# One stage for the up and down GEMM of each MLP, rounded products first in a first tile, and attention scores from three rounded products

### What is the reference?

```python
def squared_relu_mlp(h, w1, w2):                       # mlp0, mlp1: 1024 -> 4096 -> 1024
    return jnp.square(jax.nn.relu(h @ w1)) @ w2

def _conv_ffn(h, w_up, conv_w, conv_b, w_down):        # ffn0, ffn1: 1024 -> 2 * 2816 -> 1024
    gate, val = jnp.split(h @ w_up, 2, axis=-1)
    return (jax.nn.silu(_dwconv3(gate, conv_w, conv_b)) * val) @ w_down

def one(qblk):                                         # 16 heads, 96 features, 512 queries, 768 keys
    s = jnp.einsum('bqhd,bkhd->bhqk', qblk, k, preferred_element_type=jnp.float32) * scale
    p = jax.nn.softmax(s, axis=-1).astype(v.dtype)
    return jnp.einsum('bhqk,bkhv->bqhv', p, v)
```

### What does the change do?

There are three parts. First, `mlp_stages` and `ffn_stages` become `mlp_stage` and `ffn_stage`, each one stage for both GEMMs; the code of the down GEMM moves into a class `RowsGemm`, which `residual_gemm_stage` uses too. The first one or two chunks of the hidden tiles are rounded before the last tiles of the up GEMM are done (`begin_high`, `begin_low`). The first chunk of the down GEMM takes its banks in an order that begins with free ones, waits for each of the others alone (`freed`), and does all products with the high part ahead of those with the low part. Second, tile 0 of every up-type GEMM (`multiply_tiles`) does its products with the rounded activations for all k, and only then those with the low part. Third, the exact scores of the attention become three rounded products; GpSimd makes the low part of k, VectorE that of q, the row of the maximum moves into the rounded tensors, and the staging of heads has two slots in place of four.

```diff
 def multiply_tiles(self, pe, g, streams, drained, norm, beside=None, among=None):
+                bank = banks[at % len(banks)][:, 0:high.shape[-1]]
+                if isinstance(n, int) and n == 0:
+                    for k in range(g.kt):
+                        pe.wait_ge(norm.rounded, norm.rounded_of(s, k))
+                        pe.matmul(bank, wl[:, k, :], high[:, k, :], start=k == 0, stop=False)
+                        pe.matmul(bank, wh[:, k, :], high[:, k, :], start=False, stop=False)
+                    for k in range(g.kt):
+                        pe.wait_ge(norm.parts_ready, s * KD + k + 1)
+                        last = pe.matmul(bank, wh[:, k, :], low[:, k, :], start=False, stop=k == g.kt - 1)
+                    continue
                 for k in range(g.kt):
-                    if isinstance(n, int) and n == 0:
-                        pe.wait_ge(norm.parts_ready, s * KD + k + 1)
...
+class RowsGemm:
...
+    def begin_high(self, act, hidden_ready):
+        for n in range(self.begun):
+            act.wait_ge(hidden_ready, (n + 1) * self.kc)
+            self.round_high(act, n, n, n)
+    def scalar(self, act, ready=None):
...
+            def chunk(n, at, turn):
+                if at >= 2:
+                    act.wait_ge(core.chunk_done, n + (g.c0 - 1))
+                if at == 0 and not g.ahead:
+                    core.split_high(act, g, n, at, turn)
+                if at == 1 and self.begun:
+                    act.wait_ge(core.chunk_done, g.c0)
+                if at == self.begun and ready:
+                    ready()
+                if at >= self.begun:
+                    self.round_high(act, n, at, n - lo)
+                if at:
+                    core.split_high(act, g, n, at, turn)
...
+    def tensor(self, pe, freed=None, order=range(8)):
...
+                if first and not p:
...
+                    pe.wait_ge(act_high, 1)
+                    for b, bank, outs, cols in sums:
+                        if freed:
+                            freed(pe, b)
+                        for kk in range(KC):
+                            pe.matmul(bank, wl[:, kk, outs], high[0][:, kk, cols], start=kk == 0, stop=False)
+                            pe.matmul(bank, wh[:, kk, outs], high[0][:, kk, cols], start=False, stop=False)
+                    pe.wait_ge(act_low, 1)
+                    for b, bank, outs, cols in sums:
+                        for kk in range(KC):
+                            m = pe.matmul(bank, wh[:, kk, outs], low[0][:, kk, cols], start=False, stop=False)
+                    m.then_inc(core.chunk_done, 1)
+                    return
...
-def mlp_stages(core, name, up, down, gain, among=None):
+def mlp_stage(core, name, up, down, gain, among=None):
+    LAST = 2
...
+            def _(act):
+                core.split_high_all(act, up, norm, among, lambda: rows.begin_high(act, hidden_ready))
+                rows.scalar(act, lambda: act.wait_ge(hidden_ready, up.tiles))
...
+            def _(pe):
+                core.multiply_tiles(pe, up, [(parts, core.ps[0:RING])], up_drained, norm, among=among)
+                def freed(pe, b):
+                    if b < RING:
+                        pe.wait_ge(up_drained, RING + up.tiles - RING + b + 1)
+                rows.tensor(pe, freed, (4, 5, 6, 7, 0, 1, 2, 3))
...
+                rounds(dve, lo, up.tiles - LAST, up.per, tile)
+                rows.begin_low(dve)
+                for n in range(up.tiles - LAST, up.tiles):
+                    tile(n, n, 0)
+                rows.vector(dve)
-        residual_gemm_stage(core, name + "_down", down, [(tiles_of(hid), core.x, T, None)])
...
-def ffn_stages(core, layer, up, down, mod, with_ctx):
+def ffn_stage(core, layer, up, down, mod, with_ctx):
...
+                rows.tensor(pe, freed, (6, 7, 0, 1, 2, 4, 3, 5))
...
+                rows.begin_high(act, hidden_ready)
...
+                        if last and j == PAIRS_TURN - 1:
+                            rows.begin_low(dve)
...
 def mla_attend_stage(core, qn, qr, kn, kr, v, spare, spare_q, spare_sums):
-    SLOTS = 4
+    SLOTS = 2
+    HIGHS = 3
...
                     if n >= SLOTS:
-                        sp.wait_ge(t_sums, (n - SLOTS + 1) * BLOCKS)
+                        sp.wait_ge(q_rest_ready, n - SLOTS + 1)
+                        sp.wait_ge(k_rest_ready, n - SLOTS + 1)
...
+                def rest(n):
+                    pool.wait_ge(rounded, n + 1)
+                    if n >= 2:
+                        pool.wait_ge(t_sums, (n - 1) * BLOCKS)
+                    pool.tensor_tensor(k_rest[:, n % 2, :], ks[:, n % SLOTS, :], k_rounded[0:QK, n % HIGHS, :], ALU.subtract) \
+                        .then_inc(k_rest_ready, 1)
+                rest(0)
                 for n in range(HEADS):
+                    if n + 1 < HEADS:
+                        rest(n + 1)
...
                 def exact(n, x):
                     if x == 0:
-                        pe.wait_ge(row_ready, n + 1)
+                        pe.wait_ge(k_rest_ready, n + 1)
+                        pe.wait_ge(q_rest_ready, n + 1)
                     if n or x >= 2:
                         pe.wait_ge(exped, n * BLOCKS + x - 1)
-                    s = n % SLOTS
-                    pe.matmul(ps[4 + x % 2][:, :], ks[:, s, x * P:(x + 1) * P], qs[:, s, :], start=True, stop=True).then_inc(t_sums, 1)
+                    h, r, at, bank = n % HIGHS, n % 2, slice(x * P, (x + 1) * P), ps[4 + x % 2][:, :]
+                    pe.matmul(bank, k_rest[:, r, at], q_rounded[0:QK, h, :], start=True, stop=False)
+                    pe.matmul(bank, k_rounded[0:QK, h, at], q_rest[:, r, :], start=False, stop=False)
+                    if x == 0:
+                        pe.wait_ge(row_ready, n + 1)
+                    pe.matmul(bank, k_rounded[:, h, at], q_rounded[:, h, :], start=False, stop=True).then_inc(t_sums, 1)
...
+                        if x == 0:
+                            if n >= 2:
+                                dve.wait_ge(t_sums, (n - 1) * BLOCKS)
+                            dve.tensor_tensor(q_rest[:, n % 2, :], qs[:, n % SLOTS, :], q_rounded[0:QK, n % HIGHS, :], ALU.subtract) \
+                               .then_inc(q_rest_ready, 1)
```

More of the change, by code:

```diff
@@ L503, in load_beside, with __init__, signals, round_high @@
         sp.dma_start(dst[:, :] if len(dst.shape) == 2 else dst[:, :, :], src).then_inc(loaded, 16)
+class RowsGemm:
+    SIGNALS = ("act_high", "act_low", "summed", "drained")
+    def __init__(self, core, name, g, streams, ctx, begun=0, spare=None):
+        self.core, self.g, self.streams = core, g, streams
+        self.nt, self.kc, self.per_pass = g.nt, g.kc, g.count // g.passes
+        self.begun = begun
+        self.starts = [sum(s[2] for s in streams[:i]) for i in range(len(streams))]
+        wide = sum(tokens for _, _, tokens, _ in streams)
+        assert len(streams) * self.nt <= 8 and self.per_pass >= 2
+        own = [core.sb(f"{name}_{part}", [P, 1 if spare else 2, self.kc, wide], ctx, F32R) for part in ("high", "low")]
+        self.high, self.low = [[own[x][:, 0, :, :], spare[x] if spare else own[x][:, 1, :, :]] for x in range(2)]
+    def signals(self, sems):
+        self.act_high, self.act_low, self.summed, self.drained = sems
+    def round_high(self, act, n, at, k):
+        for (src, x, tokens, gate), lo in zip(self.streams, self.starts):
+            last = act.activation(self.high[at % 2][:, :, lo:lo + tokens], src(k * self.kc, self.kc), ACT.Copy)
+        last.then_inc(self.act_high, 1)
+    def begin_high(self, act, hidden_ready):
[3 more added lines that the diff above has]
+    def scalar(self, act, ready=None):
+        core, g = self.core, self.g
+        for p in range(g.passes):
+            lo = p * self.per_pass
+            def chunk(n, at, turn):
[11 more added lines that the diff above has]
+                    core.split_high(act, g, n, at, turn)
+            for n in range(lo, lo + 2):
+                chunk(n, n, 0)
+            rounds(act, lo + 2, lo + self.per_pass, RING, chunk)
+        core.split_high_next(act, g)
+    def tensor(self, pe, freed=None, order=range(8)):
+        core, g, NT, KC = self.core, self.g, self.nt, self.kc
+        high, low, act_high, act_low = self.high, self.low, self.act_high, self.act_low
+        for p in range(g.passes):
+            def chunk(n, at, first=False, last=False):
+                wh, wl = core.parts(pe, g, n, at, KC)
+                if first and not p:
+                    sums = [(b, core.ps[b][:, 0:self.streams[b // NT][2]], slice(b % NT * P, (b % NT + 1) * P),
+                             slice(self.starts[b // NT], self.starts[b // NT] + self.streams[b // NT][2]))
+                            for b in order if b < NT * len(self.streams)]
+                    pe.wait_ge(act_high, 1)
[11 more added lines that the diff above has]
+                    return
+                pe.wait_ge(act_low, n + 1)
+                for t in range(NT):
```

(181 more changed lines are left out.)

148 lines of the change are left out of this document (40 added, 108 removed).

### What did one profiled run look like?

The page is one execution under the profiler, slowest core; times in us unless marked ns, Lnnn a source line. Parts: engine busy times, 40 slices in busy tenths (PEclk is TensorE's granted clock), DMA queues, the critical chain, the costliest instruction groups (busy, mean ns, idle before and its releaser), DMA issues. The chain is left out here.

```text
span 3370.0 us, 55335 instructions
## 1 busy us (share of the span) xinstructions
PE 3130.7 (93%) x21614; PEld 2485.4 (74%) x21614; DVE 1629.9 (48%) x2398; ACT 1042.0 (31%) x1587; POOL 1088.8 (32%) x519
## 2 busy tenths in 40 slices
PE   8987888999999989999899999999998989899998
PEld 7845666787878767878577788888887333489987
DVE  7834543421131435411577666555555556467731
ACT  4322322212231533222231342222233334343322
POOL 4422112454434124444222022222232035534433
PEclk9978888999999989999899999999999989999999
DMA  4234334222223112222212011111111021122222
GB/s 145 93 111 162 114 121 158 87 93 90 97 90 117 38 51 87 94 90 97 91 57 76 29 58 66 59 68 62 50 63 60 32 51 44 31 85 90 93 82 86
DMA packets 80203, 275.48 MB, mean 82 GB/s; under 512 B 9500, under 2 KB 12380, under 8 KB 79291
## 3 DMA queue, kind: packets, MB, share of 16 engines
q1 hardware_dynamic: 79771, 273.14, 24.4%
q10 hardware_dynamic: 288, 0.30, 0.0%
HBM read 263.41 MB, written 2.12 MB: 79 GB/s over the span
## 5 line engine op out<-in xcount | busy, mean ns | idle before, releaser
L207 POOL TENSOR_TENSOR weights_low<-weight_ring,weights_high 128x1024 fp32r<-128x1024 f32 x359 | 888.7, 2476 | 1615.0 <-ACT weights_high L201 1615.0
L201 ACT ACTIVATE weights_high<-weight_ring 128x1024 fp32r<-128x1024 f32 x372 | 392.4, 1055 | 854.8 <-PE bank L266 842.0
L264 PE MATMUL bank<-ffn_in_high,weights_low 128*128 128x258 f32 (+2 forms) x1408 | 438.1, 311 | 10.2 <-DVE ffn_in_low L473 6.2
L266 PE MATMUL bank<-ffn_in_high,weights_high 128*128 128x258 f32 (+2 forms) x1408 | 437.9, 311 | 0.0
L265 PE MATMUL bank<-ffn_in_low,weights_high 128*128 128x258 f32 (+2 forms) x1408 | 437.6, 311 | 0.0
L264 PEld LDWEIGHTS bank<-ffn_in_high,weights_low 128*128 128x128 f32 x1408 | 266.8, 189 | 26.4 <-issue 6.8
L265 PEld LDWEIGHTS bank<-ffn_in_low,weights_high 128*128 128x128 f32 x1408 | 267.1, 190 | 14.8
L266 PEld LDWEIGHTS bank<-ffn_in_high,weights_high 128*128 128x128 f32 x1408 | 266.2, 189 | 14.1
L264 PE MATMUL bank<-mlp_down_high,weights_low 128*128 128x512 f32 x512 | 200.9, 392 | 8.3 <-DVE mlp_down_low L573 8.3
L264 PE MATMUL bank<-mlp_in_high,weights_low 128*128 128x512 f32 x512 | 202.5, 396 | 6.2 <-DVE mlp_in_low L473 6.2
L265 PE MATMUL bank<-mlp_in_low,weights_high 128*128 128x512 f32 x512 | 201.0, 393 | 0.0
(11 more groups left out here) (567 smaller groups left out, 6325.5 us busy)
## 6 DMA issues: line engine op xcount, KB each, us to landing
weight_ring<-in_mod SPq DMA_DIRECT2D x96, 512.0 KB, 4.5
weight_ring<-in_ffn_up SPq DMA_DIRECT2D x88, 512.0 KB, 3.4
weight_ring<-in_mlp_up SPq DMA_DIRECT2D x64, 512.0 KB, 3.4
weight_ring<-in_mlp_down SPq DMA_DIRECT2D x64, 512.0 KB, 3.4
weight_ring<-in_ffn_down SPq DMA_DIRECT2D x44, 512.0 KB, 3.5
weight_ring<-in_gdn_in SPq DMA_DIRECT2D x32, 512.0 KB, 3.5
weight_ring<-in_dswa_in SPq DMA_DIRECT2D x27, 512.0 KB, 3.5
weight_ring<-in_fh_in SPq DMA_DIRECT2D x16, 512.0 KB, 3.4
```

The source lines that it names most:

```text
L201: act.activation(self.high[:, (g.s0 + at) % SPLIT, 0:g.floats], raw, ACT.Copy).then_inc(self.high_ready, 1)
L207: pool.tensor_tensor(self.low[:, slot, 0:g.floats], self.ring[:, (g.c0 + at) % RING, 0:g.floats], self.high[:, slot, 0:g.floats], ALU.subt ...
L264: pe.matmul(bank, wl, ah, start=start, stop=False)
L266: return pe.matmul(bank, wh, ah, start=False, stop=stop)
```

### What were the times without the change?

| what | value |
|---|---|
| median of three runs | 3372.61 us (3369.92 to 3381.84) |
| the profiled execution, its own time | 3371.8 us |
| its span | 3370.0 us |
| TensorE matmul busy | 3130.7 us, 93% |
| VectorE busy | 1629.9 us, 48% |
| ScalarE busy | 1042.0 us, 31% |
| GpSimd busy | 1088.8 us, 32% |

### Did it help?

Faster: a run takes 1.2% less time than it did.

| | before | after |
|---|---|---|
| median | 3377.23 us, four runs | 3334.59 us, four runs (3333.31 to 3335.93) |
| ratio | | 0.9878, 95% interval 0.9861 to 0.9895 |
| the profiled execution | 3371.8 us | 3335.9 us |
| its span | 3370.0 us | 3334.2 us |
| VectorE / GpSimd busy | 1629.9 / 1088.8 us | 1642.9 / 1127.5 us |

The medians lie 42.6 us apart, the two profiled executions 35.9 us. Most of that difference is spread of the kernel before, which also ran at 3369.92 us: the stretch from the first product of the first GEMM to that of the GDN output GEMM, most of whose code the change leaves alone, takes between 552.9 and 559.0 us in the eight profiled executions of this study. Stages are therefore compared one by one, from the first product of a stage to the first of the next.

What follows compares the result with a forecast made beforehand. TensorE was taken to bound every stretch the change touches. Borders 25 us, first tiles 6 us and attention 15 us summed to 46 us less, giving 3327 us, with a range of 3304 to 3349.

Steps and rivals of the forecast that it cites:

- The borders: Four borders between up and down GEMM: idle time nearly closed and half-speed loss removed, 28 us less 3, so 25 us gained.
- 20 us of gaps: TensorE's idle time at the four borders between up and down GEMM, 12.0 + 8.3 us in all, should nearly close.
- 8 us of half clock: Behind each border between up and down GEMM, some 4 us at half speed, so 2 us lost, 8 us in all.
- late drains: Last tiles at the joined up and down GEMMs: draining late was to take 3 us off the gain.
- The first tiles: A first tile starts on the rounded part without waiting for VectorE's low part: 0.8 us at each of eight starts, 6 us.
- The attention: Exact score blocks: three rounded products take 0.67 us in place of 0.95, 27 us over 96 blocks, of which 15 were counted.
- the smaller count: 15 us of 27 in the attention, since VectorE and GpSimd get the low parts and the stage runs closer to their chains.
- The way to slower: Attention staging: two slots delay a head's transfers until earlier low parts are made, 5 us a head, 80 us, about 3420 us.

### Why was the prediction right in total, and which step failed?

The forecast was 3327 us, in a range of 3304 to 3349; the kernel took 3334.6 us against 3377.2 before, a ratio of 0.9878 (0.9861 to 0.9895). The main cause is the closing of the four borders between up and down GEMM. With this part alone the kernel took 3343.7 us against 3373.9, 30.2 us less; with the attention's part alone 9.3 us less. That the total came within 8 us is partly luck. The traces show 40 us of the forecast 46: the borders and another GEMM gave 7 us more than forecast, while the first tiles, the attention and a slower GEMM gave 13 us less.

- **The borders: foreseen as 20 us of gaps and 8 us of half clock, less 3 us for late drains, 25 us.** The mechanism held, and a little more came. From start to start the four steps over a border fell from 4.70, 4.42, 7.42 and 5.16 us to under 0.25, 21.0 us less. The first down chunk began at a granted clock of 0.50 before and runs at 1.00 now; from its start to that of the next chunk it took 7.14, 7.84, 10.64 and 7.79 us at mlp0, mlp1, ffn0 and ffn1, and takes 5.44, 5.44, 8.52 and 5.59 now, 8.4 us less. Together that is 29.4 us: no drain came late. The early rounding of the first chunk is what does the larger part of the 21 us: with that chunk rounded behind the last hidden tile, in an otherwise unchanged joined stage, steps of 2.76 to 4.45 us came back and the kernel took 3346.6 us, 12 us more.
- The Trainium skill's page "TensorE: Matmul & The Clock Gate" describes under "HAM oscillation — how this bites in real kernels" that long waits between groups of matmuls bring the clock back to half, so that each group starts cold. The trace agrees: the chunk behind a border's gap of 4.4 to 7.4 us began at 0.50 before, and ran at 1.00 when the gap was gone.
- **A gain was not foreseen.** The new order of a first chunk also serves the four other output GEMMs. At `mixer_out`, ahead of ffn0, the first product comes after 4.71 us in place of 6.70, and the last one 73.4 us after the last product of the stage ahead, where it was 76.4. This 2.9 us stays without the other two parts too (73.9 us with the borders' part alone, 76.3 with the attention's). At the attention's output GEMM a first product that comes 0.7 us earlier gains nothing (54.8 us to the last product, before 54.7), and at the other two the runs scatter by more than a gain would be.
- **One price was not foreseen.** The down GEMM of ffn1 runs 3% slower in the joined stage, 5.60 us for a chunk where it was 5.44. Its rounded hidden tiles lie elsewhere in SBUF; 64 bytes further on, the chunk was at 5.44 us again and the GEMM 3.45 us shorter.
- **The first tiles: foreseen as 0.8 us at each of eight starts, 6 us. This step failed.** The first product does come 0.5 to 0.8 us earlier, but at none of the seven starts that have a stage ahead does the third tile start even 0.1 us earlier after that stage's last product; at mlp0 it starts after 18.4 us, as before. With this part alone the kernel took 3375.9 us against 3373.9, a ratio of 1.0008 (0.9998 to 1.0017). The step took a shorter first wait for a gain without asking for the next wait. At mlp0 that is the sum of squares on VectorE, due behind the second tile, whose end didn't move: TensorE's wait for it grew from 0.42 to 1.79 us. In the stages with two streams the 0.8 us is lost again within the first tile, since the second already starts no earlier (14.06 us against 14.08 at ffn0).
- **The attention: foreseen as 27 us, of which 15 were counted.** It was 11 us in the trace, from 201.2 to 190.1 us for its stage, and 9.3 by the median of the kernel with this part alone. The size of a block was misread. The 0.95 us from an exact block to the value product are two records of 0.43 us and 0.09 us for the change to the value product, which stays (0.33 us from the last rounded product, against 0.23 between two). The three products take 0.70 us, not 0.67. So a block gains 0.16 us, 16 us for 96 blocks and not 27. Some 5 us of them are given back, most of it at the turn of a head. There the step from the last exact product to the next scores exceeds the product itself by 0.37 and 0.68 us in turn, 0.21 and 0.56 before, since a shorter block covers less of the chain through ScalarE's row copy (0.14 us a head, 2 us in all; that the row copy is what ends this wait no run has tested). And the first rounded product behind a head's transposes takes 0.32 us in place of 0.23, 15 times (1.4 us). About 1 us more goes elsewhere, in part at the start of the stage, where the first exact block comes 9.2 us after the first scores in place of 8.6.
- The reason given for the smaller count was wrong too: that VectorE and GpSimd, which make the low parts, would hold the stage back. With the low parts of all heads from the third on left out, two heads took 21.59 us, as with them (21.60). That the count of 15 us came near the 11 is therefore luck: it was cut down for a reason that doesn't hold, from a gain that was too large.
- The Trainium skill's page "FP8 and Floating Point Precision" says under "TensorE Precision Notes" that a true float32 product passes four times through the array. The trace agrees in size: 0.86 us for a float32 block against 0.23 us for one rounded product. By the Trainium skill's four passes, three rounded products would save an estimated quarter of a block, 0.21 us; the trace has 0.16.
- **The way to slower, that two staging slots would hold back a head's transfers by 5 us a head**, did not come about: a head takes 10.8 us, before 11.5.

In the two traces the sum is 29.4 us at the borders, 2.9 us at `mixer_out` and 11.1 us in the attention, less 3.4 us for the pace of ffn1: 40.0 us, where the profiled executions lie 35.9 us apart. Most of the rest is spread: the first stretch, up to the GDN output GEMM, happened to take 2.9 us longer in the trace after, and that from the attention's input GEMM to its scores 1.5 us longer, in a range of 158.9 to 162.4 us over the eight traces.

### What carries over to other kernels?

Where two GEMMs follow each other, the border costs the wait for the first operand and the clock behind it; preparing the second GEMM's first chunk ahead of the first one's last tiles, and beginning in free banks, removed both here (without the early preparation the kernel took 12 us more; the free banks were not tested alone). A start that is made earlier gains nothing until the next thing that the engine waits for has been looked up: follow the trace to the third or fourth tile before counting it. The same idea gained nothing at the first tiles and 2.9 us at `mixer_out`. To price a product on TensorE, take the distance between two of its own kind, not to one of another kind.

### What was not expected of the hardware?

The same products at the same full clock run at two paces, by where their operands lie: 216 or 222 of 128x512 in 50 us, with only 64 bytes of difference in the place of the moving operands. What of the place matters is open: the slow place started 64 bytes past a multiple of 128 and the fast ones on such a multiple, but the runs tried just this one shift. Other stages of the same kernels show that the remainder is not all of it: the GDN input GEMM, whose rounded tiles also start 64 bytes past a multiple of 128, ran at 216 products in 50 us in both kernels, but the window attention's input GEMM, with the same remainder, at 176 or 177 in 40 us. The Trainium skill's page "SBUF — State Buffer" lets a float32 operand start at any multiple of four bytes (under "Operand start alignment") and adds of this rule: "This is about legality, not speed"; the runs here show that a legal place can cost 3% of a GEMM's time.

A change from rounded products to the value products, which stand in the rows as 128*64 in place of 128*128, costs about 0.1 us on TensorE (0.33 us from start to start in place of 0.23).
